# Rebuilding the first phase of a two-block transformer kernel: modulation rows in five homes, another order of the attention steps on VectorE, and the normalisation of routed tokens moved into the expert loop

## The edit

`w_mod` is cut in another way. The first 2048 columns come as four chunks `W_A`, each two of the eight row blocks (a partition gets two runs of 8 KB); the other 4096 columns come as eight chunks `W_B`, each one row block (one run of 16 KB). Bytes and matmul counts are unchanged, and partial sums over the row blocks stay in PSUM across chunks. The ring becomes a table with a home for each chunk: five rotating homes (0, 1, 2, 3 and slot 5), and `W_KV` gets one of its own. `wo_att` now uses slot 5 and moves behind all chunks; the first `wo_*` to be issued is `wo_conv`. Slot 5 holds the rows of ctx first, so SP waits for `xn_ready` 2 ahead of `W_Q`.

```diff
-        order = [(W_MOD, 0), (W_MOD, 1), (W_MOD, 2), (W_MOD, 3), (W_KV, 0), (W_Q, 0), (W_GB, 0), (W_MOD, 4), (W_MOD, 5), (W_GC, 0),
-                 (W_MOD, 6), (W_MOD, 7), (W_U, 0), (W_MOD, 8), (W_MOD, 9), (W_MOD, 10), (W_MOD, 11)]
+        order = [(W_A, 0, 0), (W_A, 1, 1), (W_A, 2, 2), (W_A, 3, 3), (W_KV, 0, 4), (W_Q, 0, 5), (W_GB, 0, 0), (W_B, 0, 1), (W_B, 1, 2),
+                 (W_GC, 0, 3), (W_B, 2, 5), (W_U, 0, 0), (W_B, 3, 1), (W_B, 4, 2), (W_B, 5, 3), (W_B, 6, 5), (W_B, 7, 0)]
...
+                if kind == W_A:
+                    sp.dma_start(chunk(kind, i), w_mod[:, 2 * i:2 * i + 2, 0:2 * D]).then_inc(w_full[s], 16)
+                elif kind == W_B:
+                    sp.dma_start(chunk(kind, i), w_mod[:, i, 2 * D:6 * D]).then_inc(w_full[s], 16)
```

```diff
-                    last = v.tensor_scalar(pick[:, h, t, :], iota_r[:, 0:CAP], posadj[:, t, bass.ds(it * 2 + h, 1)], None,
-                                           ALU.is_equal)
+                    v.tensor_scalar(pick[:, h, t, :], iota_r[:, 0:CAP], posadj[:, t, bass.ds(e, 1)], rstd[:, 4 + t:5 + t],
+                                    ALU.is_equal, ALU.mult)
...
-                v.transpose(xTe[:, h], PS[:, 2 * h, 0:256].rearrange("p (q j) -> p j q", j=KD)).then_inc(S["xe_ready"], 1)
+                v.transpose(xTe[:, h], PS[:, 2 * h, 0:256].rearrange("p (q j) -> p j q", j=KD))
+                v.drain()
+                v.tensor_tensor(xTe[:, h], xTe[:, h], wide(scale_pc, KD, CAP), ALU.mult)
+                v.drain()
+                v.tensor_tensor(xTe[:, h], xTe[:, h], wide(shift_pc, KD, CAP), ALU.add).then_inc(S["xe_ready"], 1)
...
+                picks(it * 2 + (h + 2), h)
```

More of the change, by code:

```diff
@@ L173, in build @@
         pT = slot5.take(2, 2, 4 * P)
[L175 to L179, removed]
+        junk = flat(probs.rearrange("p a b c -> p (a b) c"))[:, 0:D]
         metarow, metahn = flat(mixT)[0:META, 0:D], flat(mixT)[0:META, D:2 * D]
@@ L878, in _ @@
             last.then_inc(S["conv_ready"], 1)
-            mod_rows(1)
+            v.wait_ge(S["ld_rows"], 112)
+            v.wait_ge(S["mod_psum"], 12)
+            for half in range(2):
+                v.tensor_tensor(modB[:, 4 * half:4 * half + 4, :], shaped(PS[:, half, :], 4, P), bias[:, 4 * half:4 * half + 4, :],
+                                ALU.add).then_inc(S["modB_rows"], 1)
             v.wait_ge(S["convsd_done"], 1)
@@ L1349, in _, with scores @@
             conv_blocks(W_GC, CV)
-            modulate(6)
-            modulate(7)
+            for k in range(2, 5):
+                modulate_B(k)
             conv_blocks(W_U, 2 * CV)
-            for k in range(8, 12):
-                modulate(k)
+            modulate_B(5)
+            modulate_B(6)
+            pe.wait_ge(S["qkT_ready"], 1)
+            def scores(p):
+                t, j = p // 4, p % 4
+                if p == 1:
+                    pe.wait_ge(S["modB_rows"], 2)
+                if p >= 2:
+                    pe.wait_ge(S["p_ready"], 2 * p - 2)
+                for gg in range(2):
+                    last = mm(PS[:, s_bank(p) + gg, :], qT[64 * gg:64 * gg + 64, j, P * t:P * t + P], kT[64 * gg:64 * gg + 64, :],
+                              start=True, stop=True)
+                last.then_inc(S["s_psum"], 1)
+            scores(0)
+            modulate_B(7)
             pe.wait_ge(S["convsq_done"], 1)
@@ L1359, in _ @@
             last.then_inc(S["convms_psum"], 1)
[L1362 to L1372 removed]
+            scores(1)
             def turned(p):
@@ L1404, in mixed @@
                 return last
-            scores(0)
-            scores(1)
             for p in range(N_PAIRS):
@@ L1457, in _ @@
                        start=i == 0, stop=i == KD // 2 - 1, skip_group_check=True)
-            x_T(3)
-            route_part(1).then_inc(S["lgT_psum"], 1)
+            route_part(1, 0)
+            route_part(1, 1).then_inc(S["lgT_psum"], 1)
+            for b in range(4, 6):
+                mm(PS[:, b, :], zeros, consts[:, 0:CW], start=True, stop=True)
             pe.wait_ge(S["lgT_ready"], 1)
```

296 lines of the change are left out of this document (153 added, 143 removed).

## What the kernel has to compute

```python
sh1, sc1, gt1, sh2, sc2, gt2 = split(silu(c) @ w_mod + b_mod, 6)      # w_mod 1024 x 6144, also for c_ctx
hx = rms_norm(x, norm1_g) * (1 + sc1) + sh1                            # hc likewise from ctx
q, k, v, gb, gc, u = split(hx @ w_in)                                  # per-head norm of q, k; axial rope
a  = softmax(q k^T / 8) v                                              # 8 heads, 256 queries, 512 keys
cv = gb * conv3(gc * u)
x  = x + gt1 * (concat(head_rms(a), head_rms(cv)) @ w_out)
h2 = rms_norm(x, norm2_g) * (1 + sc2) + sh2
group, two of 32 experts, weights = route(h2 @ w_group, h2 @ w_router)
y  = sum over the two experts of weight * ((silu(h2 @ w_gate[e]) * (h2 @ w_up[e])) @ w_down[e])
x  = rms_norm(x + gt2 * y, final_g)                                    # then the second block
```

## Where the time went without the edit

| what | value |
|---|---|
| time, median of 3 runs | 1695.16 us (1692.99 to 1695.68) |
| the profiled execution | 1695.44 us, span 1693.6 us |
| busy share of the span | TensorE 79%, VectorE 16%, ScalarE 12%, GpSimd 3% |
| mean DMA rate | 265 GB/s over the span, 448.81 MB |
| mean granted TensorE clock | 0.907 of full speed |

### One profiled run, no edit

How to read it: one execution, slowest core, us unless ns; L and a number is a source line. 1 busy time by engine, 2 the same in 40 slices (tenths; PEclk the granted TensorE clock), 3 DMA queues, 4 the chain that set the end, 5 groups by cost and what they waited for, 6 DMA issues and landing times.

```text
span 1693.6 us, 21319 instructions
## 1 busy us (share of the span) xinstructions
PE 1342.3 (79%) x9498; PEld 831.5 (49%) x9498; DVE 278.2 (16%) x670; ACT 201.7 (12%) x351; POOL 50.1 (3%) x87
## 2 busy tenths in 40 slices
PE   3986787655566665655555799999999999999998
PEld 3675543222222222222222566788544587788843
DVE  1313342111111111111111212213111100200001
ACT  3201211000000000000000122310001200100000
POOL 2101010000000000000000100000000000000000
PEclk9988898888888877877778899999999999999999
DMA  9698336999999999999999632243334244444441
GB/s 323 228 293 342 152 122 264 433 427 434 430 430 434 427 432 432 428 433 430 431 433 427 257 118 100 100 150 130 109 110 149 100 149 149 149 149 149 149 149 50
DMA packets 97284, 448.81 MB, mean 265 GB/s; under 512 B 3997, under 2 KB 35905, under 8 KB 84817
## 3 DMA queue, kind: packets, MB, share of 16 engines
q1 hardware_dynamic: 93952, 439.10, 65.3%
q10 hardware_dynamic: 1552, 5.84, 0.9%
q0 software_dynamic: 1728, 3.11, 0.6%
HBM read 446.97 MB, written 1.06 MB: 265 GB/s over the span
## 4 chain that ended last, share of the span: by engine, by line
issue 89%; DMA 4%; PE 4%; POOL 1%; SPq 1%; POOLq 1%; DVE 0%; DVEq 0%; ACT 0%
DMA mem<-in_w_mod 2%; PE PS L1337 2%; PE PS L1316 2%; DMA mem<-in_w_in 1%; SPq L357 1%; DMA mod_rows<-mem 1%; PE PS L1276 1%; SPq L362 0%; POOL mem L448 0%; POOLq L473 0%; POOL mem L491 0%; POOLq L471 0%; POOL mem L474 0%; POOLq L480 0%; POOLq L447 0%
## 5 line engine op out<-in xcount | busy, mean ns | idle before, releaser
L1498 PE MATMUL PS<-mem 128*32 128x384 f32 x2048 | 232.8, 622 | 199.2 <-DMA mem<-in_w_up 196.7
L1498 PEld LDWEIGHTS PS<-mem 128*32 128x32 f32 x2048 | 74.5, 137 | 350.7 <-DMA mem<-in_w_up 210.7
L1538 PE MATMUL PS<-mem 128*128 128x256 f32 (+1 forms) x768 | 174.3, 387 | 0.8 <-DVE mem L1074 0.8
L1538 PEld LDWEIGHTS PS<-mem 128*128 128x128 f32 x768 | 146.1, 191 | 25.4 <-DVE mem L1074 1.2
L1260 PE MATMUL PS<-mem 128*128 128x512 f32 x320 | 139.4, 593 | 1.0 <-DVE mem L1165 1.0
L1808 PE MATMUL PS<-mem 128*128 128x256 f32 x640 | 138.3, 379 | 0.0
L1808 PEld LDWEIGHTS PS<-mem 128*128 128x128 f32 x640 | 121.5, 190 | 16.5
L1506 PE MATMUL PS<-mem 128*32 128x256 f32 x1536 | 89.5, 381 | 47.2 <-DVE mem L1043 47.2
L1260 PEld LDWEIGHTS PS<-mem 128*128 128x128 f32 x320 | 60.2, 190 | 75.2 <-issue 73.5
L1506 PEld LDWEIGHTS PS<-mem 128*32 128x32 f32 x1536 | 47.5, 110 | 96.1 <-DVE mem L1043 34.1
L1041 DVE TENSOR_TENSOR mem<-mem,PS 128x192 f32<-128x192 f32 x32 | 11.3, 354 | 429.4 <-ACT mem L643 429.4
(11 more groups left out here) (299 smaller groups left out, 1098.6 us busy)
## 6 DMA issues: line engine op xcount, KB each, us to landing
mem<-in_w_gate SPq DMA_DIRECT2D x32, 3072.0 KB, 28.6
mem<-in_w_up SPq DMA_DIRECT2D x32, 3072.0 KB, 35.5
mem<-in_w_down SPq DMA_DIRECT2D x32, 3072.0 KB, 39.1
mem<-in_w_in SPq DMA_DIRECT2D x26, 2048.0 KB, 7.8
mem<-in_w_mod SPq DMA_DIRECT2D x12, 2048.0 KB, 17.8
mem<-in_w_ffn_in SPq DMA_DIRECT2D x22, 1024.0 KB, 7.2
mem<-in_w_ffn_out SPq DMA_DIRECT2D x5, 2048.0 KB, 7.9
mem<-in_w_ret_out SPq DMA_DIRECT2D x4, 2048.0 KB, 8.1
```

What stands on the lines that cost most here:

```text
L1498: last = mm(PS[32 * gg:32 * gg + 32, 2 * h + 1, 0:384], xTe[:, h, c, :], slots[:, 3 * h:3 * h + 2, o:o + 192], start=c == 0, stop=c == KD ...
L1538: last = mm(PS[:, bank, off:off + n], w[:, c, col:col + P], rhs(c), start=c == 0, stop=c == KD - 1, skip_group_check=True)
```

## Expected

The expert loop was taken as paced by transfers at 431 GB/s, starting from the first gate and up. Terms of -10.6 to the attention, -16.9 and -4.5 gave -32.0 on 1695.44: 1663 us, range 1655 to 1672.

## Timing with the edit

The kernel now needs 1.7% less time.

The changed kernel takes **1665.74 us** (median of 4 runs, 1664.59 to 1667.48) beside 1694.52 for the kernel before on the same chip: ratio 0.9834, 95% interval 0.9818 to 0.985. The prediction said 1663.0, range 1655 to 1672. The profiled execution took 1664.59 us, 30.85 less than the one of before; its span is 1662.8 us and its mean granted clock 0.918.

A forecast was written before the change was run, and what follows sets the result against it.

The forecast's parts named there:

- Every microsecond by which the first gate and up moves is a microsecond of the total.: Expert loop: paced by transfers at 431 GB/s, it ends a fixed time after the first expert's gate and up.
- 1: q, k, v start at: Start, four chunks and x: longer runs win little, -0.6 us, ends -3 and +9; q, k, v at 44.0.
- 2: from there to the end of `W_U`: TensorE from q, k, v through `W_U`: 81.6 us, so `W_U` ends at 125.6 instead of 135.1.
- 3: from there to the end of the last chunk: Last `w_mod` chunk: lands after 9.5 us, gap of 4 to 5 us stays, ends at 138.7, -10.6 us.
- 3: from there to the first `row_max`: Convolution's squares, norm and products ahead of attention: old chain of 6.65 us unchanged, first `row_max` at about 145.3.
- 4: to the end of the last `turned`: Attention, eight pairs: 36.5 us instead of 53.4, -16.9; steps of 4.45 us, one or two `turned` at lower clock.
- 5: to the first gate and up's end, less than before by: Projection and routing: -1.1, -2.2 and -2.3 us, 1.1 given back, together -4.5, ends -2 and -6.
- x lands last: Rival at the start: x loses share to SP's longer runs, lands at about 35 us; +9, 1672; chance 0.13.
- The gap ahead of `W_U`: TensorE's wait of 8.2 us for `W_U` goes; `W_U` itself then takes 13.98 us instead of 16.46.
- the 1.1 that I gave back: Routing's end: 1.1 us reserved because gate and up follows an idle stretch and may take 8.22 instead of 5.37.
- The rivals on the slow side: Rows read back too late, for instance 1705, chance 0.02; all `turned` at the lower clock, +12, 1675, chance 0.06.
- The loop: Each expert gets 1.0 us more between gather and gate, hidden by the 7.10 us up-weights wait; uncovered, 32 us.

The follow-up runs named there:

- old order: Changed kernel with VectorE's old order in the attention (next pair's maximum, this pair's diagonal, eviction), all else as changed: 1681.1 us, ratio 0.993.
- order alone: Kernel before with nothing but VectorE's new order in the attention: 1675.47 us, ratio 0.990.
- x first: Changed kernel with ctx and x issued first on SP's queue instead of on ScalarE's: 1659.97 us, ratio 0.9807.
- work added in the loop: Changed kernel with four multiplications by 1.0 behind the shift of each expert's tokens: 1669.82 us, ratio 0.9852.
- 32 partitions a transfer: Changed kernel with each `W_A` chunk moved as four transfers of 32 partitions, runs of 8 KB kept: 1678.29 us, ratio 0.9914.
- best version: Changed kernel with ctx and x first on SP's queue, last chunk in home 1, convolution's squares matmuls ahead of that chunk's `modulate`: 1653.43 us, ratio 0.9766.

## Afterwards

### Why the prediction was right

**"Every microsecond by which the first gate and up moves is a microsecond of the total."** This held in every kernel. Profiled time less the end of the first gate and up:

| kernel | time, us | first gate and up ends | difference |
|---|---|---|---|
| before | 1695.44 | 272.59 | 1422.9 |
| changed | 1664.59 | 241.39 | 1423.2 |
| old order | 1678.84 | 257.28 | 1421.6 |
| order alone | 1674.46 | 253.30 | 1421.2 |
| x first | 1658.60 | 235.22 | 1423.4 |
| work added in the loop | 1669.40 | 247.41 | 1422.0 |
| 32 partitions a transfer | 1676.16 | 252.90 | 1423.3 |
| best version | 1653.47 | 230.08 | 1423.4 |

That end moves by 42.5 us, and the difference stays within 2.2; in the five kernels not listed it lies between 1421.5 and 1423.9, so that all 13 lie within 2.8.

The terms, as parts of the profiled execution:

| part | predicted | measured |
|---|---|---|
| 1: q, k, v start at | 44.0 | 47.63 |
| 2: from there to the end of `W_U` | 81.6 | 81.1 |
| 3: from there to the end of the last chunk | 13.1 | 12.5 |
| 3: from there to the first `row_max` | 6.6 | 5.9 |
| 4: to the end of the last `turned` | 36.5 | 36.5 |
| 5: to the first gate and up's end, less than before by | 4.5 | 5.4 |
| sum, first gate and up ends earlier by | 32.0 | 31.2 |

**That the sum came so near is in part luck.** The start missed by 3.6 us; four other terms came out 0.5 to 0.9 better than said, which took back 2.8 of it. The mechanisms of the other parts held, as below.

**The start is the step that failed**: "-0.6 us", measured +3.0. One of the signs that I had named for being wrong, x's first use after 30 us, came. I had the mechanism as a rival, "x lands last", at a chance of 0.13, and set it against the trace of before, where x had come at 23 us beside SP's short runs. Those short runs, or the slow issue that goes with them, were the likely reason that it came so early, as the runs of 2, 4 and 8 KB show: the row that I set against the rival spoke for it. The rival came true in part: x landed at 31.8 and not at 35, and from its landing to q, k and v were 15.85 us (31.78 to 47.63), not 17 to 18. The Trainium skill, "DMA: Bandwidth & Descriptors", section "Queues, rings and completion order", says that an engine takes turns between queues packet by packet. If longer runs make larger packets, the runs here go the way of that rule (x after 28.6 us beside runs of 8 KB, after 17.3 beside runs of 2 KB); it deserved more than the 0.13 that I gave the rival.

**The gap ahead of `W_U`** went, and only the 0.93 us of "issue" inside the block is there now. **The last chunk** landed after 8.79 us, between the two ends of 7.8 and 10.5, and the gap of "some 4 to 5 us" was 4.17. **From there to the first `row_max`** I took the old chain's length unchanged; it is 0.8 shorter (5.87 for 6.65), since the convolution's squares took 1.98 and not 2.76 us.

**The attention** is right to the digit, partly by luck: from the second `turned` (155.67) to the last (181.59) are six steps of 4.32 instead of 4.45 us, and from the first to the second 4.83 instead of 3.1, of which the lower clock, allowed for apart, is some 1.7. VectorE and ScalarE in series set the pace, as said, and one `turned` ran at the lower clock.

**Projection and routing**, by its own three terms: to VectorE's start in the routing -0.9 (209.38 to 249.49 before, 183.61 to 222.78 now; predicted -1.1, which its own terms do not give: they come to -1.5 with the zero matmuls at the higher clock and to nothing at the lower, and the two took 1.98 us), from the one-hot tables to the first expert's tables 4.0 instead of 6.14 (predicted 4.0), from there to gate and up 4.6 instead of 6.9 (predicted 4.6). What did not come is the 1.1 that I gave back for a gate and up at the lower clock: it ran in 5.37 us. The reserve had a reason, though: with the last chunk in another home the group took 7.06, with work added 8.20.

**The rivals on the slow side** did not come: no wait for the rows read back (L923), and no `turned` at the lower clock but the first. **The loop** hides the scaling of the gathered tokens, as the run with added work shows, and from 600 to 870 us it moved 431 GB/s, as before.

### What to carry to other kernels

Find the one event from which the rest of the time is fixed, here the first gate and up, and cost every edit by what it does to that event; measure it in each run too, and it tells apart what moved from what only varies. When a transfer is recut, ask what it does to the small transfers of other queues that run beside it: their landing can move by ten microseconds with no byte changed. Where two engines work in turns, put the step that the other engine waits for ahead of the step that nobody waits for yet; here that was more than half of the gain.

### What the runs showed of the hardware

- A transfer of 1 MB in runs of 4 KB on ScalarE's queue landed after 17.3, 21.1 and 28.6 us, as SP's chunks beside it, the same bytes, had runs of 2, 4 and 8 KB.
- SP spent 24.18, 10.34 and 2.30 us on issuing these same chunks: with short runs the queue's engine is held in the issue itself. In the changed kernel it is held a little later, at the parts of `w_in` (31.49 us for three, the wait for `xn_ready` among it).
- With the four chunks in transfers over 32 partitions in place of 128, runs as they were, the core moved 214 and 221 GB/s in the two halves of the first 50 us, the DMA share at 0.96 and 1.03; with whole chunks it moved 322 and 400. Why is open; it was not tried further.
- The first gate and up took 5.37 us behind a wait of 1.89, 7.06 behind one of 1.87, and 8.20 behind one of 3.73. The wait right ahead of it does not settle the clock alone; what else does was not settled.
